# A two-layer transformer block: new order of loads, sums and splits at the start, a turned router product, and a pass count that is read later

### What does this kernel compute?

```python
for l in range(DEPTH):
    h = rms_norm(x, norm1_g[l])
    x = x + mixer_block(h, w_in[l], ...)          # h @ w_in, attentions, y @ w_o
    h = rms_norm(x, norm2_g[l])
    if l % 2 == 0:
        x = x + swiglu(h, ffn_w_gate[j], ffn_w_up[j], ffn_w_down[j])
    else:                                         # moe_swiglu
        logits = h @ w_router                     # 1024 -> 8
        top_v, top_i = lax.top_k(logits, 2)
        ...                                       # softmax of the two, then
        for e in range(8):
            out = out + combine[:, e:e+1] * swiglu(h, w_gate[e], w_up[e], w_down[e])
return rms_norm(x, final_norm_g)
```

### What does the change do?

It has four parts.

1. Start: the input x is loaded by SyncE's queue right behind the first half of the first weight unit, ahead of the second half, and the small tables go behind the fifth unit. ScalarE and VectorE split x and the first two weight units in a new order, the second unit in halves too. Eleven identity products instead of nine stand ahead.
2. C4 goes through its banks within each row block instead of bank after bank.
3. Sums of squares: VectorE folds the eight blocks of squares to two, three and two before TensorE adds them up (before: eight, five and six), and the sum and the spread of layers 0 and 1 move from C4 into C0.
4. Router: the router's weights are the stationary operand, four row blocks at four column groups of the array, and x (256 columns) moves; ScalarE copies the result, two transposes turn it, and VectorE adds the four parts. `keep_hot` (identity times 176 to 256 columns of expert weights) replaces `keep_busy` there. The read of the pass count moves behind the two fixed passes.

```diff
-SQ_BLOCKS = (tuple(range(KD)), (0, 1, 2, 6, 7), (0, 1, 4, 5, 6, 7))
+SQ_BLOCKS = ((0, 1), (0, 1, 2), (0, 1))
...
             sp.dma_start(unit(0, "raw", 4, w0)[:, 0:2, :], src0[:, 0:2, :]).then_inc(s_first, 16)
-            sp.dma_start(unit(0, "raw", 4, w0)[:, 2:4, :], src0[:, 2:4, :]).then_inc(load_of(0)[0], 16)
+            for q, (k0, k1) in enumerate(((0, 2), (2, 4), (4, 8))):
+                if q == 2:
+                    sp.dma_start(unit(0, "raw", 4, w0)[:, 2:4, :], src0[:, 2:4, :]).then_inc(load_of(0)[0], 16)
+                sp.dma_start(xf[:, k0:k1, :], t["x"][:, k0:k1, :]).then_inc(s_x[q], 16)
...
-                if n == 1:
-                    sp.dma_start(xf[:, 4:8, :], t["x"][:, 4:8, :]).then_inc(s_x[2], 16)
+                if n == RING - 1:
...
-            for q in range(2):
-                act.dma_start(xf[:, 2 * q:2 * q + 2, :], t["x"][:, 2 * q:2 * q + 2, :]).then_inc(s_x[q], 16)
...
                         input_hi(0, 0, 2)
+                        act.wait_ge(s_x[1], 16)
+                        input_hi(0, 2, 4)
                         act.wait_ge(*load_of(0))
                         act.activation(slot(0, "hi", 2 * half)[:, half:], slot(0, "raw", 2 * half)[:, half:], ACT.Copy).then_inc(hi_done, 1)
-                        act.wait_ge(s_x[1], 16)
-                        input_hi(0, 2, 4)
-                        split_hi(1)
                         act.wait_ge(s_x[2], 16)
-                        input_hi(0, 4, 8)
+                        input_hi(0, 4, 6)
+                        half = unit_size(1) // 2
+                        act.wait_ge(*load_of(1))
+                        act.activation(slot(1, "hi", 2 * half)[:, 0:half], slot(1, "raw", 2 * half)[:, 0:half], ACT.Copy).then_inc(first_hi, 1)
+                        input_hi(0, 6, 8)
+                        act.activation(slot(1, "hi", 2 * half)[:, half:], slot(1, "raw", 2 * half)[:, half:], ACT.Copy).then_inc(hi_done, 1)
                         input_squares(0, 4)
+                        split_hi(2)
                         input_squares(4, 8)
-                        split_hi(2)
...
+            def fold_squares(done, to, of, n, last=False):
+
+                dve.wait_ge(sq_done, done)
+                ins = dve.tensor_tensor(xT[:, to:to + n, :], xT[:, to:to + n, :], xT[:, of:of + n, :], ALU.add)
...
                             split_lo(2)
+                            fold_squares(SQ_DONE[0], 0, 4, 4)
+                            fold_squares(SQ_DONE[0], 0, 2, 2, last=True)
...
-            keep_busy(proj_bank(0), 9)
+            keep_busy(proj_bank(0), 11)
...
-                            if name == "C4":
-                                m, norm_step = NORM_AT[l, step]
+                            for kk in range(4):
+                                if name == "C4":
+                                    if n + kh < 2 and kk == 2:
+                                        unit_ready(n + kh)
+                                    pe.wait_ge(in_lo, NORM_AT[l, step][0] * KD + 4 * kh + kk + 1)
                                 for b in range(len(banks)):
-                                    for kk in range(4):
...
-                                    if (kh, b) == (1, 0):
-                                        sum_squares(m, FIRST[l, norm_step][2])
...
+                                    ins = bank_part(b, kk)
+                                if (name, kh, kk) == ("C0", 0, 2):
+                                    sum_squares(2 * l, FIRST[l, ("norm", 0)][2])
+                                if (name, kh, kk) == ("C0", 1, 1):
+                                    spread_scale(2 * l, FIRST[l, ("norm", 0)][2])
...
                 for k in ks:
-                    for tt in range(TT):
-                        ins = plain(aux_bank(a)[:, tt * NE:(tt + 1) * NE], xT[:, k, tt * P:(tt + 1) * P], r_gain[:, k, :],
-                                    start=k == 0 and tt == 0, stop=k == KD - 1)
+                    g = k % 4
+                    ins = plain(aux_bank(a)[g * OV:(g + 1) * OV, 0:T], r_gain[:, k:k + 4, :].rearrange("p a b -> p (a b)"), xT[:, k, :],
+                                start=k < 4, stop=k >= 4)
                 return ins
 
+            def keep_hot(bank, n, w):
+
+                for _ in range(n):
+                    plain(bank[:, 0:w], ident[:, :], e_unit(0)[:, 0, 0:w])
+
...
-            logits(range(0, 3))
+            logits(range(0, 4))
+            proj_read(pe, FIRST[1, ("wo", 1)][1])
+            pe.wait_ge(loaded_e[0], 32)
+            keep_hot(idle, 2, 176)
             columns(2)
...
-            logits(range(7, 8)).then_inc(aux_done, 1)
-            proj_read(pe, FIRST[1, ("wo", 0)][1])
-            keep_busy(proj_bank(FIRST[1, ("wo", 0)][1]), 6)
+            logits(range(7, 8)).then_inc(logits_done, 1)
+            keep_hot(idle, 1, 224)
+            pe.wait_ge(logits_copied, 1)
+            for tt in range(TT):
+                ins = pe.transpose(aux_bank(a)[:, T + tt * P:T + (tt + 1) * P], ehid[:, tt * P:(tt + 1) * P], ident[:, :])
+            ins.then_inc(aux_done, 1)
+            keep_hot(idle, 4, 224)
...
-            keep_busy(proj_bank(FIRST[1, ("wo", 0)][1]), 4)
+            keep_hot(idle, 2, 256)
...
-            pe.wait_ge(iters_ready, 1)
-            last = pe.value_load(ids[0:1, POSITIONS + 1:POSITIONS + 2], min_val=NE // 2 - 1, max_val=POSITIONS // 2 - 1)
...
             for i in range(STATIC):
                 full_pass(i, i == 0)
+            pe.wait_ge(iters_ready, 1)
+            last = pe.value_load(ids[0:1, POSITIONS + 1:POSITIONS + 2], min_val=NE // 2 - 1, max_val=POSITIONS // 2 - 1)
```

More of the change, by code:

```diff
@@ L115 @@
 XT_AT = {k: (g, ks.index(k)) for g, ks in enumerate(XT_BANKS) for k in ks}
-BEHIND = {("branch", 7): 0, ("branch", 8): 0, ("wof", 2): 1, ("down", DOWN_END[0]): 0, ("down", DOWN_END[1]): 0}
+BEHIND = {("C0", 0): 0, ("branch", 7): 0, ("branch", 8): 0, ("wof", 2): 1, ("down", DOWN_END[0]): 0, ("down", DOWN_END[1]): 0}
 STEPS = {l: mixer_steps(l) + ([("norm2", 0)] + dense_steps() if l == 0 else [("xT", 0)]) for l in range(LAYERS)}
@@ L354, in build @@
         sinks = sb("sinks", [LAYERS * SWA_H])
-        router, r_gain = sb("router", [KD, NE]), sb("r_gain", [KD, NE])
+        router, r_gain = sb("router", [KD, NE]), sb("r_gain", [KD + 3, NE])
         least = sb("least", [NE, NE])
@@ L478, in build @@
         e_used, xe_ready, xe_filled = sem("e_used"), sem("xe_ready"), sem("xe_filled")
+        logits_done, logits_copied = sem("logits_done"), sem("logits_copied")
         hid_filled, sg_ready, hid_ready = sem("hid_filled"), sem("sg_ready"), sem("hid_ready")
@@ L586, in _ @@
                     sp.dma_start(sinks[:, :], t["swa_sinks"].rearrange("l h -> (l h)").partition_broadcast(P)).then_inc(s_small, 16)
-                    sp.dma_start(router[:, :, :], t["moe_router"][0].rearrange("(k p) e -> p k e", p=P)).then_inc(s_small, 16)
+                    sp.dma_start(router[:, :, :], t["router"]).then_inc(s_small, 16)
                     sp.dma_start(normg[:, :], t["gla_norm_g"][0].partition_broadcast(P)).then_inc(s_normg, 16)
@@ L670, in _ @@
             pool.wait_ge(s_small, 64)
-            pool.tensor_tensor(r_gain[:, :, :], router[:, :, :],
+            pool.memset(r_gain[:, KD:KD + 3, :], 0.0)
+            pool.tensor_tensor(r_gain[:, 0:KD, :], router[:, :, :],
                                gain[:, 3 * KD:4 * KD].unsqueeze(2).broadcast_to([P, KD, NE]), ALU.mult).then_inc(router_ready, 1)
@@ L832, in _ @@
                         columns_out(3)
+                        act.wait_ge(logits_done, 1)
+                        act.activation(ehid[:, 0:T], aux_bank(ROUTER_AUX)[:, 0:T], ACT.Copy).then_inc(logits_copied, 1)
                         rows_square(2)
@@ L1055, in input_lo @@
                                              op0=ALU.mult, op1=ALU.subtract).then_inc(in_lo, 1)
-            def fold_squares(m, to, of, n):
-                dve.wait_ge(sq_done, SQ_DONE[m] - 1)
-                dve.tensor_tensor(xT[:, to:to + n, :], xT[:, to:to + n, :], xT[:, of:of + n, :], ALU.add).then_inc(sq_folded, 1)
+            def fold_squares(done, to, of, n, last=False):
+                dve.wait_ge(sq_done, done)
+                ins = dve.tensor_tensor(xT[:, to:to + n, :], xT[:, to:to + n, :], xT[:, of:of + n, :], ALU.add)
+                if last:
+                    ins.then_inc(sq_folded, 1)
+                else:
+                    link(ins)
             def token_scale(m, a):
@@ L1071, in token_scale, with token_row @@
                 dve.tensor_scalar(diag[:, P:T], ident[:, :], nrm[:, 4, 1:2], None, ALU.mult).then_inc(diag_ready, 1)
+            def token_row(m, a):
                 aux_filled(dve, a + 1)
@@ L1115, in _ @@
                     n, p, a, hi0 = FIRST[l, step]
-                    for u in splits_before(l, step):
+                    for j, u in enumerate(splits_before(l, step)):
+                        if name == "C4" and j == 1:
```

(73 more changed lines are left out.)

### Where does the old version spend its time?

The page is one execution under the profiler, slowest core; times in us unless marked ns, Lnnn a source line. Parts: engine busy times, 40 slices in busy tenths (PEclk is TensorE's granted clock), DMA queues, the critical chain, the costliest instruction groups (busy, mean ns, idle before and its releaser), DMA issues.

```text
span 1063.5 us, 21943 instructions
## 1 busy us (share of the span) xinstructions
PE 1047.7 (99%) x9641; PEld 866.2 (81%) x9641; DVE 516.7 (49%) x755; ACT 402.3 (38%) x619; POOL 12.9 (1%) x57
## 2 busy tenths in 40 slices
PE   7999999999999999999999999999999999999996
PEld 7998999999999999999999999996554554564552
DVE  4566776578467565465577755853112112111112
ACT  5553654635354344347346564441111011011012
POOL 3000000000000000000000000000000000000000
PEclk9999999999999999999999999998999999999998
DMA  6443544555455465544435438896999999999971
GB/s 214 165 162 91 176 154 134 174 190 198 164 178 180 143 223 191 178 154 167 148 98 181 149 110 308 300 384 251 407 414 414 409 412 414 411 411 414 412 282 40
DMA packets 56910, 255.38 MB, mean 240 GB/s; under 512 B 7505, under 2 KB 7537, under 8 KB 56818
## 3 DMA queue, kind: packets, MB, share of 16 engines
q1 hardware_dynamic: 55954, 252.41, 64.5%
q10 hardware_dynamic: 864, 1.59, 0.4%
HBM read 252.93 MB, written 1.05 MB: 239 GB/s over the span
## 4 chain that ended last, share of the span: by engine, by line
PE 95%; DMA 2%; DVE 1%; ACT 1%; issue 0%; ACTq 0%; DVEq 0%
PE ps L1604 37%; PE ps L1599 16%; PE ps L1600 16%; PE ps L1601 16%; PE ps L1593 3%; PE ps L1595 3%; PE ps L1594 3%; DMA raw<-in_dense 1%; PE ps L1812 1%; DMA x<-in_x 1%; ACT w_hi L705 0%; DVE w_lo L1005 0%; PE ps L2046 0%; PE ps L2054 0%; PE ps L2037 0%
## 5 line engine op out<-in xcount | busy, mean ns | idle before, releaser
L1005 DVE TENSOR_TENSOR w_lo<-raw,w_hi 128x1536 fp32r<-128x1536 f32 (+2 forms) x157 | 248.4, 1604 | 128.6 <-ACT w_hi L705 128.2
L705 ACT ACTIVATE w_hi<-raw 128x1536 fp32r<-128x1536 f32 (+2 forms) x157 | 210.2, 1360 | 155.7 <-DMA raw<-in_dense 153.8
L1599 PE MATMUL ps<-hT_hi,w_hi 128*128 128x256 f32 (+1 forms) x752 | 216.3, 288 | 4.1 <-DVE hT_lo L1054 4.1
L1600 PE MATMUL ps<-hT_lo,w_hi 128*128 128x256 f32 (+1 forms) x752 | 213.8, 284 | 0.0
L1601 PE MATMUL ps<-hT_hi,w_lo 128*128 128x256 f32 (+1 forms) x752 | 213.4, 284 | 0.0
L1604 PE MATMUL ps<-e_ring,xe 128*32 128x352 f32 (+2 forms) x2560 | 199.7, 463 | 0.0
L1604 PEld LDWEIGHTS ps<-e_ring,xe 128*32 128x32 f32 x2560 | 107.4, 111 | 82.8 <-issue 47.4
L1599 PEld LDWEIGHTS ps<-hT_hi,w_hi 128*128 128x128 f32 (+1 forms) x752 | 142.6, 190 | 8.4 <-issue 7.7
L1601 PEld LDWEIGHTS ps<-hT_hi,w_lo 128*128 128x128 f32 (+1 forms) x752 | 142.6, 190 | 0.6
L1600 PEld LDWEIGHTS ps<-hT_lo,w_hi 128*128 128x128 f32 (+1 forms) x752 | 142.4, 189 | 0.5
L1604 PE MATMUL ps<-e_ring,ehT 128*32 128x512 f32 x880 | 101.1, 593 | 0.0
(11 more groups left out here) (328 smaller groups left out, 1407.1 us busy)
## 6 DMA issues: line engine op xcount, KB each, us to landing
e_ring<-in_experts SPq DMA_DIRECT2D x128, 704.0 KB, 12.1
raw<-in_dense SPq DMA_DIRECT2D x112, 768.0 KB, 4.4
e_ring<-in_experts SPq DMA_DIRECT2D x88, 512.0 KB, 10.7
raw<-in_dense SPq DMA_DIRECT2D x42, 512.0 KB, 3.6
raw<-in_dense SPq DMA_DIRECT2D x3, 544.0 KB, 3.7
raw<-in_dense SPq DMA_DIRECT2D x2, 272.0 KB, 4.2
x<-in_x ACTq DMA_DIRECT2D x2, 256.0 KB, 7.1
x<-in_x SPq DMA_DIRECT2D x1, 512.0 KB, 8.3
```

The lines of the kernel that those rows point to most:

```text
L705: act.activation(slot(n, "hi", k), slot(n, "raw", k), ACT.Copy).then_inc(hi_done, 1)
L1005: dve.tensor_tensor(slot(n, "lo", k), slot(n, "raw", k), slot(n, "hi", k).bitcast(F32), ALU.subtract).then_inc(lo_done, 1)
L1599: pe.matmul(out, wh, hi, start=first, stop=False, skip_group_check=True)
L1600: pe.matmul(out, wh, lo, start=False, stop=False, skip_group_check=True)
```

### How long did it take before?

| what | before |
|---|---|
| median of 3 runs | 1061.6 us (1061.4 to 1068.05) |
| profiled execution: its time / its span | 1065.22 us / 1063.5 us |
| granted TensorE clock, mean of the span | 0.986 |
| TensorE matmuls (PE) busy | 1047.7 us (99%) |
| VectorE (DVE) busy | 516.7 us (49%) |
| ScalarE (ACT) busy | 402.3 us (38%) |
| chain that ended last, by engine | PE 95%, DMA 2%, DVE 1%, ACT 1% |
| DMA | 255.38 MB, mean 240 GB/s |

### Faster or slower?

Change in run time: -1.5%.

The changed kernel takes 1045.91 us (median of 4 runs, 1045.19 to 1046.31) against 1062.66 us (1061.4 to 1068.05) for the kernel before on the same occasion: the ratio is 0.9848, with a 95% interval of 0.9816 to 0.9879. The span falls from 1063.5 to 1044.5 us, by 19.0 us in the two profiled executions; that of the kernel before took 1065.22 us, 2.6 us above its median, so the pair shows somewhat more than the medians do.

A forecast was written before the change was run, and what follows sets the result against it. TensorE, busy 99% of the span, was taken to bound the kernel at the start and in the router. Savings of 4 + 5.4 + 2 + 5 = 16.4 us, less 1.5 us for new waits, gave 1046.5 us, range 1039 to 1054.

The forecast's parts named there:

- The start gives about 4 us, as waits: Kernel start: with x loaded first and finer splits, the first product's wait and a later stall shrink, about 4 us less.
- 48 records of the sums go, 5.4 us: Sums of squares: folding to two, three and two blocks removes 48 one-column records, 5.4 us; folds land on VectorE off-chain.
- Shorter sums give 2 us of clock back: Behind the sums: granted clock of 0.90 and 0.91 loses about 1.6 and 1.8 us; shorter sums return 2 us.
- Wider fills hold the router's clock, 5 us: Router: if wider fills hold the clock, gather falls from 7.09 to about 3.6 us, first expert products gain 1.5: about 5.
- The logits themselves gain little: Router logits: little gain expected, since a copy and two transposes eat what they save.
- The pass count removes a wait that a faster gather would meet: Between router and experts: moving the pass count only removes a wait that a faster gather would meet; no size given.
- The gain carries through the expert stage: Expert stage: at 410 GB/s, perhaps DMA-held, but it starts when the first expert product frees a buffer, so gain carries through.
- 1.5 us are lost to new waits: Whole kernel: 1.5 us taken off the summed gain for new waits on splits.

### Why was the prediction right in its time, and where a step of it was not?

The main cause of the measured outcome is the shortening of the sums of squares. With nothing but the number of their one-column products put back in the changed kernel, the time rose from 1045.9 to 1057.0 us: 11.1 us of the 14 to 17 that the change brings. 5.4 us of that are the products themselves (48 matmul records of 0.113 us). Of the other 5.7 us the profiled run shows about 4.6 as TensorE's clock, which fell to half behind each of the three sums, and 0.9 as a wait in the attention of layer 0. The rest is the router (4.1 us when it alone is put back whole) and the start (3.7 us when it alone is put back whole). The three do not add up: together they make 18.9 us. In the profiled run of each the clock is at half somewhere, which differs from run to run; how these losses combine was not settled.

The steps one by one:

- *The start gives about 4 us, as waits.* Put back whole, it costs 3.7 us. The size was right, the contents only in part: in the profiled pair the waits saved are about 1.7 us (the first product starts 1.4 us earlier and a stall of 1.7 us is gone, but a new one on the second weight unit sets it back by 1.4). Half clock until 16.8 us, which the changed kernel does not have, made 3.1 us there, and the prediction had no term for it. The order of the loads of x, which it named first, is worth 0.9 us when it alone is put back; the finer splits, the orders of the products and the two added fills were put back only together with it, so their shares stay open.
- *48 records of the sums go, 5.4 us.* Right: 76 became 28, at the same 0.113 us each, and the folds on VectorE cost nothing that could be seen.
- *Shorter sums give 2 us of clock back.* This is the step that failed in size. With the long sums put back, half clock behind them cost 4.6 us in the profiled run, and the median rose by 5.7 us beyond the products' own time. The prediction took 2 of the 3.4 us that its rows showed (0.90 over 16 us, 0.91 over 20 us) and did not look behind the norm in front of the dense feed-forward part, where the kernel before ran at 0.57 over 4 us.
- *Wider fills hold the router's clock, 5 us.* The size held: the gather went from 7.09 to 3.80 us, the first 240 expert records from 19.86 to 18.28 us, and the time from the last dense product to the gather from 8.4 to 7.4 us, 5.9 us in all in the profiled pair; the whole old router in the changed kernel cost 4.1 us. The named cause was wrong. With the old fills (identity products of 128 columns) in the changed router the kernel took 1045.5 us at the same clock of 0.997 to 0.998. With the wide fills (176 to 256 columns) in the old router, the rest as before, it took 1058.4 us, no gain that can be told from the kernel before, at 0.984 to 0.995. With the whole old router in the changed kernel the clock was 0.989 to 0.995. What goes with a held clock there is the turned product (with its copy and transposes): two groups of eight records with 256 moving columns in 0.64 and 1.21 us, in place of 12 and 20 records with 8 columns that took 1.40 and 2.30 us. All eight runs of the changed kernel, four with the wide and four with the old fills, lie at 0.997 to 0.998. It is not the only way: one profiled run with the old logits and the wide fills kept 1.00 through the router, and what decides that was not found. "The logits themselves gain little" was therefore wrong as well: their own time is small, but with their new form the gather behind them ran at full clock.
- *The pass count removes a wait that a faster gather would meet.* The trace agrees, without a run of the count alone: where the old router kept its clock, TensorE idled 1.37 us between the gather and the first expert product, and the count was written only 0.24 us after the gather ended.
- *The gain carries through the expert stage.* Right: that stage took 340.0 and 338.3 us from its first product to the end.
- *1.5 us are lost to new waits.* The new stall took 1.24 us, but in three other profiled runs with the same new start it took 1.29, 0.71 and 0.36 us. Between the norms the lead of the dense products over the kernel before shrank by another 1.0 us in layer 0, 0.5 us in the dense feed-forward part and 0.8 us in layer 1; how much of that is waits was not separated.

So the total came out at 1046.5 against 1045.9 us because terms erred on both sides: too little for the clock, and a sum of savings that was taken to add up. That they met within 0.6 us is luck; that the sums, the router and the start are each worth some microseconds is not.

The kernel before is also less steady than a median of three showed. In 26 later runs it took 1056.5 to 1064.3 us at granted clocks of 0.993 to 0.983: the six at 0.993 took 1056.5 to 1059.5 us, the six at 0.983 took 1063.5 to 1064.3. The changed kernel's four runs lie within 1.1 us, at 0.997 and 0.998.

### What carries over to other kernels?

A TensorE that is busy without a gap can still run at half clock: read the granted clock in narrow windows behind every run of products with few moving columns, and give a price to the products that follow as well as to the small ones. Fold on an engine with room, and let the wide operand move (256 columns over 32 columns of weights) rather than the narrow one; a fill between products is worth its place only if taking it out alone shows a loss. When a kernel's time scatters, set the granted clock of each run beside its time before judging a change by a median of three.

### What did the runs show of the hardware that was not expected?

TensorE's clock fell behind work and not only behind waiting: in the kernel before, 3.63 us of one-column products back to back, with the engine shown as busy throughout, were followed by half clock, and so were 2.29 and 2.73 us, and so were all three again when they were put back in the changed kernel. It is not certain each time: in the kernel before with wide fills in its router, the same 2.29 us were followed by 1.00. In the changed kernel, 0.95, 1.39 and 0.95 us of them were followed by 1.00. Of the two levels, half is 1.2 GHz: 256 columns step by 0.21 us there and by 0.117 us at 1.00. The Trainium skill (TensorE: Matmul & The Clock Gate, "What's actually happening") says that the slow clock is the default and that activity releases it, and that the number of slow products at the start differs between runs of the same kernel. The traces agree: they show the two levels, and with the same start the kernel before took its first 32 dense products at half rate in one profiled run and 23 in another, in which only the router's fills were changed. They add that one-column products, though they keep the engine's busy share at 100%, did not always keep the clock up.

In the kernel before, the first stretch read a granted clock of 1.00 from 8 to 16 us while its products stepped at half rate. The first change of the clock that shows in this trace lies at about 16.8 us; ahead of it the column cannot be relied on, and the time per product is what to trust.

Eight records of 256 columns, each on a quarter of the array, took 0.64 us together, 0.08 each, against 0.28 for one on the whole array (four in 1.11 us). The Trainium skill (TensorEngine Tiling (Array Packing), "Overview") gives up to four times for such tiles; here it is about 3.5 times.
